# Dilated attention: where the value matmuls stand in TensorE's order within a step

**Profiler page.** How to read it: one execution, slowest core, us unless ns; L and a number is a source line. 1 busy time by engine, 2 the same in 40 slices (tenths; PEclk the granted TensorE clock), 3 DMA queues, 4 the chain that set the end, 5 groups by cost and what they waited for, 6 DMA issues and landing times. The chain is left out here.

```text
span 4550.3 us, 68139 instructions
## 1 busy us (share of the span) xinstructions
PE 4121.0 (91%) x26139; PEld 3298.4 (72%) x26139; DVE 2172.3 (48%) x4738; ACT 1491.6 (33%) x3419; POOL 502.4 (11%) x527
## 2 busy tenths in 40 slices
PE   7999999799769899999979957979999989979799
PEld 4777789567558688778857746857777767758687
DVE  5364111267666542111127766732670356657554
ACT  4001443166422220144226622421111357731211
POOL 3021000200010120000020001021440001000100
PEclk9999999899789899999989978989999989989899
DMA  4244121820245531222271034542111133347221
GB/s 186 86 153 139 71 78 59 270 83 14 92 144 207 194 113 67 98 73 77 107 233 54 14 131 159 202 158 79 63 73 74 45 98 119 96 171 269 93 84 61
DMA packets 231158, 521.52 MB, mean 115 GB/s; under 512 B 47002, under 2 KB 101354, under 8 KB 221490
## 3 DMA queue, kind: packets, MB, share of 16 engines
q1 hardware_dynamic: 207220, 436.11, 27.4%
q0 software_dynamic: 23616, 81.06, 5.0%
HBM read 320.66 MB, written 196.43 MB: 114 GB/s over the span
## 5 line engine op out<-in xcount | busy, mean ns | idle before, releaser
L72 PE MATMUL tm_tacc<-tm_tw_hi,hT_hi 128*128 128x384 f32 (+1 forms) x1120 | 415.3, 371 | 20.8 <-DVE tm_tw_lo L881 9.4
L74 PE MATMUL tm_tacc<-tm_tw_hi,hT_lo 128*128 128x384 f32 (+1 forms) x1120 | 410.0, 366 | 0.0
L73 PE MATMUL tm_tacc<-tm_tw_lo,hT_hi 128*128 128x384 f32 (+1 forms) x1120 | 409.9, 366 | 0.0
L72 PE MATMUL tz_tacc<-tz_tw_hi,hT_hi 128*128 128x512 f32 x896 | 361.9, 404 | 14.6 <-POOL tz_tw_lo L910 8.9
L72 PE MATMUL cm_acc<-hT_hi,cm_wb_hi 128*128 128x512 f32 (+1 forms) x912 | 360.8, 396 | 0.0
L74 PE MATMUL tz_tacc<-tz_tw_hi,hT_lo 128*128 128x512 f32 x896 | 356.1, 397 | 0.0
L73 PE MATMUL tz_tacc<-tz_tw_lo,hT_hi 128*128 128x512 f32 x896 | 356.0, 397 | 0.0
L74 PE MATMUL cm_acc<-hT_hi,cm_wb_lo 128*128 128x512 f32 (+1 forms) x912 | 343.2, 376 | 0.0
L73 PE MATMUL cm_acc<-hT_lo,cm_wb_hi 128*128 128x512 f32 (+1 forms) x912 | 343.1, 376 | 0.0
L779 DVE SCALAR_TENSOR_TENSOR tm_ds<-tm_dg,tm_ds 128x512 f32<-128x512 f32 (+1 forms) x40 | 25.6, 639 | 523.5 <-ACT tm_ds L773 523.5
L72 PEld LDWEIGHTS tm_tacc<-tm_tw_hi,hT_hi 128*128 128x128 f32 x1120 | 210.8, 188 | 66.6 <-POOL tm_tw_lo L910 17.4
(11 more groups left out here) (375 smaller groups left out, 8737.6 us busy)
## 6 DMA issues: line engine op xcount, KB each, us to landing
scr_z<-tz_tz SPq DMA_DIRECT2D x112, 256.0 KB
scr_zcm<-cm_zo SPq DMA_DIRECT2D x96, 256.0 KB, 2.0
scr_ztm<-tm_tz SPq DMA_DIRECT2D x68, 256.0 KB, 2.0
scr_xres<-out_x POOLq DMA_DIRECT2D x34, 512.0 KB, 4.1
cm_area<-in_w_ada POOLq DMA_DIRECT2D x64, 256.0 KB, 3.2
scr_z<-out_xn POOLq DMA_DIRECT2D x32, 512.0 KB, 4.8
mo_z<-scr_z SPq DMA_DIRECT2D x16, 1024.0 KB, 5.1
tz_traw<-in_w_in SPq DMA_DIRECT2D x7, 2048.0 KB, 7.8
```

Of the source, the lines that this page charges most:

```text
L72: nc.tensor.matmul(out, ah, bh, start=start, stop=False)
L73: nc.tensor.matmul(out, ah, bl, start=False, stop=False)
L74: return nc.tensor.matmul(out, al, bh, start=False, stop=stop)
```

**Starting point.**

| what | value |
|---|---|
| time, median of 3 runs | 4551.31 us (4544.69 to 4555.25) |
| span of the profiled execution (no other time of it is recorded) | 4550.3 us |
| TensorE matmul busy, whole span | 4121.0 us (91%) |
| dilated attention, first and last value matmul | 3696.0 and 4032.1 us |
| matmul busy from 3696 to 3820 us | 112.75 of 124.00 us |
| matmul busy from 3820 to 3940 us | 117.19 of 120.00 us |
| matmul busy from 3940 to 4035 us | 85.36 of 95.00 us |
| granted TensorE clock in these three stretches | 0.99, 1.00, 0.98 |

**Computes.**

```python
DILATIONS = ((128, 1), (512, 4), (2048, 16)); BLK = 128

def _dilated_branch(q, k, v, window, dilation):
    # the sequence is split into `dilation` residue classes, each in blocks of 128 positions;
    # a block of queries attends to its own block of keys and to the one before it
    ...
    scores = jnp.einsum('nbqhd,nbkhd->nbhqk', qs, kk).astype(jnp.float32) * (HEAD_DIM ** -0.5)
    scores = jnp.where(valid[None, :, None], scores, NEG)
    m = jnp.max(scores, axis=-1, keepdims=True)
    e = jnp.exp(scores - m)
    den = jnp.sum(e, axis=-1, keepdims=True)
    out = jnp.einsum('nbhqk,nbkhd->nbqhd', (e / den).astype(v.dtype), vv)
    lse = (m + jnp.log(den))[..., 0]
    ...

def _dilated_attention(q, k, v):
    # three branches, weighted by a softmax over their log-sum-exps
    ...
```

**Change tried.** In a step, the value matmuls of the step before are moved from behind the first pair's transposes to the end, behind the second pair's transposes.

```diff
                         spread(s + AHEAD)
                     if s < NS:
                         transposes(s, 0)
-                    if 1 <= s <= NS:
-                        values(s - 1)
                     if s >= 2:
                         back(s - 2)
                     if s < NS:
                         transposes(s, 1)
+                    if 1 <= s <= NS:
+                        values(s - 1)
```

**After the run.** Change in run time: +0.13%.

The changed kernel took 4556.09 us (median of 20 runs, 4551.48 to 4564.66), the kernel before 4551.21 us in the same comparison. The ratio is 1.0013 with a 95% interval of 1.0007 to 1.0019: about 5 us slower, where 6 us faster had been forecast. The span of the profiled execution is 4552.6 us.

The account below looks back on a forecast made before the run. TensorE was taken as nearly always busy in the middle of the dilated attention, so only its own time per step could be saved; 5 us and 1 to 2 us made about 6 us: 4551.3 - 6 = 4545 us, range 4535 to 4555.

Parts of the forecast that it names:

- The step that failed: Dilated attention: values and transposes back wait for one ScalarE copy, so that wait stays behind the first pair's transposes; no cost counted.
- Pauses saved: TensorE's weight loads: one or two 0.17 us pauses fall away per step; 0.2 us for some 28 full steps, 5 us.
- Steps with query transposes: 29 steps: new 0.25 us wait for ScalarE's copy, against a saved pause and up to 0.16 us; gain 1 to 2 us.
- The last third: Half-width steps: block's pitch of 5.63 us runs round ScalarE's output copy, store and VectorE's wait, without TensorE; nothing counted.
- The way to a slower time that the prediction named: 29 steps: wait for ScalarE's copy costs 0.3 us net each, nothing comes back elsewhere; 4560 us; chance of slower 0.15.

**Why the prediction was wrong.**

The main cause: moving the values away uncovered a wait. In every second step the transposes back write into a PSUM bank that ScalarE has just been told to empty, and that copy of 0.58 us is the last thing in ScalarE's step, behind four exponentials and the copy of the value products. With the values in between, TensorE worked while the copy ran; with the transposes back directly behind the first pair's transposes, its matmuls stand still, in a usual full step for 0.42 us. Usual even full steps grew from 3.66 to 4.12 us. With that copy put ahead of the exponentials, and TensorE's new order kept, they took 3.57 us and the kernel 4535.03 us, against 4552.43 before the change (some 8 us of these 17 come from another gain, in the steps with query transposes, told in the last section); with only the transposes back put ahead of the values, and nothing else changed, they again took 4.12 us and the kernel 4565.55 us.

Point by point:

- The step that failed: "values and the transposes back both wait for the same ScalarE copy, so that wait keeps its place behind the first pair's transposes". That is half of what the program says. The transposes back wait for the copy of the value products in every step, and in even steps for the copy out of their own output bank as well. The second wait cost nothing in the old order: the copy ended 0.82 us before the loads that needed it in a usual full step (3841.89 and 3842.71 us) and 0.25 us before them in a usual block of the last third, so no row of the profile before named it. In the new order TensorE's matmuls waited for it 29 times, 20.6 us in all, where the forecast had put nothing. Not all of that is loss, since a part was spent before on the values' own wait and on a pause.
- Pauses saved: one or two per step, 0.17 or 0.34 us, were forecast. It is one, because scores behind values have the pause too. Odd full steps went from 3.66 to 3.51 us, 0.15 us, where 0.2 us had been counted for each of some 28 full steps. The mechanism was right, and the sign of the result was set by the even steps, which lost 0.46 us: a pair of full steps went from 7.32 to 7.63 us.
- Steps with query transposes: the new wait for ScalarE's copy of these transposes was put at 0.25 us and is 0.33 us. The 0.16 us that was to come back from VectorE's earlier copy did not come: the idle time ahead of the query transposes stayed at 0.33 us, although that copy now ended 1.29 us ahead of them, so VectorE had not been what they waited for, although the profile named it. Even steps of this kind took 4.08 us in place of 3.92, where a gain of 0.05 us a step had been counted. The stretch as a whole moved by 0.26 us only: its odd steps wait for loads and took up a part of the difference, and the trace before had lost about 1.6 us there (an estimate) while the granted clock was 0.50.
- The last third: nothing was counted, since its pitch ran through ScalarE's copy of the output, the store and VectorE's wait for it. Its sum did stay the same, 87.18 us in both traces, but not for that reason, and that is luck: the usual pair of steps, 5.53 to 5.63 us before, took 5.84 us with the new wait of TensorE, and 5.39 us with that copy put ahead of the exponentials. Two steps of 4.50 us in the trace before, behind store waits of 2.38 and 2.19 us, and one of 3.48 us at the lower clock have no match after the change and made up for it.
- The way to a slower time that the prediction named, the wait for ScalarE's copy of the query transposes, was another copy than the one that counted. That way had been priced at 4560 us; that this lies nearer to the measured 4556.09 us than the forecast of 4545 us does is luck.

**What to carry to other kernels.**

Before moving a block of work, read every wait of what will stand in its place, not only the one that the profile shows: a wait that is covered has no row. For each of them compare when its releaser ended in the old trace with when the moved instruction would now want to start; here 0.82 us of cover in a usual full step stood against a move forward by 1.02 us of values and a pause of 0.17 us. And when such a wait is uncovered, look at the releasing engine's order too: in the changed kernel the copy could have run while ScalarE was idle (the transposes back that fill the bank ended at 3845.25 us, the exponentials began at 3846.00 us), and only its place in ScalarE's program made it late.

**What the runs showed of the hardware that was not expected.**

The idle time of TensorE's weight loads between groups is 0.17 us from transposes to values or scores, from values to transposes, and also from values (128x64 weights) to scores (64x128 weights); from scores to transposes it is 0.23 us, and between two groups of transposes it is absent where nothing is waited for. In the trace before, where the granted clock was 0.50, the pauses of 0.17 us were 0.33 us.

With the O bank's copy early, the stretch of the steps with query transposes fell too, from 131.56 to 123.08 us, and from the fourth on each of these steps took 4.08 us. The transposes of queries wait for a load of x, and SyncE issues that load behind the store of the finished block, which waits for the O bank's copy. Timeline of the changed kernel, SyncE's queue: the store, 0.03 us after the copy ended (3749.91), and behind it the load of x.

```profile
3749.94 0.32 SPq L2344 DMA_DIRECT2D scr_branch<-br_o  x1
3750.30 0.43 SPq L2324 DMA_DIRECT2D br_x<-scr_z  x1
```

And the weight loads of the same kernel, where the query transposes after that have 1.25 us of idle time in place of 0.33 us:

```profile
3754.99 0.42 PEld L2371 LDWEIGHTS br_T<-ident,br_x 128*128 128x128 f32 x4 [1.25 <-issue]
```

The profile names no releaser there, but the landings do. This is the view of the loads of x (L2324) that were issued from 3740 to 3760 us in the changed kernel:

```profile
DMA to landing us min/median/max: 4.1/4.6/5.1
```

Issued at 3740.72, 3750.30 and 3759.39 us, they landed 5.1, 4.6 and 4.1 us later, and the query transposes that need them loaded at 3745.90, 3754.99 and 3763.50 us, each within 0.1 us of the landing. So the idle time is the load of x; no run moved the load alone. The kernel before has these waits too (such odd steps took 4.3 to 5.7 us there at the full clock), which is one reason that the early copy did more than take back the loss: it left the kernel 17 us faster than before the change.
